# Recurrent mixers of a hybrid decoder step: sample tokens spaced over four row and column groups of TensorE, states loaded a stage ahead, head norm on ScalarE

**Profiler page.** One profiled execution on the slowest core, in us unless ns is written; L12 is line 12 of the kernel. 1 busy time (PEld: TensorE's weight loads), 2 busy tenths in 40 slices (PEclk: granted clock), 3 DMA queues, 4 the chain that ended last, 5 costly groups with the idle time before them and its releaser, 6 DMA issues. The chain is left out here.

```text
span 5176.0 us, 114243 instructions
## 1 busy us (share of the span) xinstructions
PE 4823.3 (93%) x49477; PEld 3695.2 (71%) x49477; DVE 3264.3 (63%) x6374; ACT 2189.4 (42%) x3047; POOL 691.8 (13%) x318
## 2 busy tenths in 40 slices
PE   6899999999588999999986889999999789999998
PEld 3677789985325677799964357778998467778997
DVE  3595778543444776687445249676854459577844
ACT  2575333434102773333433047534343257534343
POOL 0362000000100560000000026300000136200000
PEclk8899999999788999999997589999999799999999
DMA  2444444444154444444440134444444144444443
GB/s 89 126 159 159 146 149 148 156 166 143 44 196 144 137 161 154 150 147 151 160 157 8 57 115 167 159 147 152 144 156 163 56 135 160 159 147 149 147 158 125
DMA packets 286871, 717.72 MB, mean 139 GB/s; under 512 B 25667, under 2 KB 103188, under 8 KB 285348
## 3 DMA queue, kind: packets, MB, share of 16 engines
q1 hardware_dynamic: 286374, 710.42, 41.4%
HBM read 679.65 MB, written 30.67 MB: 137 GB/s over the span
## 5 line engine op out<-in xcount | busy, mean ns | idle before, releaser
L1493 DVE SCALAR_TENSOR_TENSOR b_lo<-raw,b_hi 128x1024 f16<-128x1024 f32 x800 | 980.2, 1225 | 894.8 <-ACT b_hi L1302 889.5
L1394 PE MATMUL ps<-x_hi,b_hi 128*128 128x320 f16 x4608 | 1272.9, 300 | 23.6 <-DVE x_lo L247 23.2
L1302 ACT ACTIVATE b_hi<-raw 128x1024 f16<-128x1024 f32 x800 | 843.1, 1054 | 1029.1 <-PE ps L1415 1029.1
L1395 PE MATMUL ps<-x_lo,b_hi 128*128 128x320 f16 x4608 | 1273.6, 300 | 0.0
L1412 PE MATMUL ps<-w_hi,b_lo 128*128 128x256 f16 x4096 | 1118.2, 273 | 0.0
L1412 PE MATMUL ps<-w_lo,b_hi 128*128 128x256 f16 x4096 | 1118.0, 273 | 0.0
L1412 PE MATMUL ps<-w_hi,b_hi 128*128 128x256 f16 x4096 | 1117.7, 273 | 0.0
L1415 PE MATMUL ps<-w_lo,b_hi 128*128 128x64 f16 x4096 | 789.3, 193 | 0.0
L1415 PE MATMUL ps<-w_hi,b_lo 128*128 128x64 f16 x4096 | 789.3, 193 | 0.0
L1415 PE MATMUL ps<-w_hi,b_hi 128*128 128x64 f16 x4096 | 789.0, 193 | 0.0
L1382 POOL TENSOR_TENSOR b_lo<-raw,b_hi 128x1024 f16<-128x1024 f32 x288 | 617.2, 2144 | 1082.7 <-ACT b_hi L1300 1082.6
(11 more groups left out here) (245 smaller groups left out, 7093.3 us busy)
## 6 DMA issues: line engine op xcount, KB each, us to landing
raw<-in_peer_uT SPq DMA_DIRECT2D x512, 512.0 KB, 3.3
raw<-in_peer_v SPq DMA_DIRECT2D x512, 512.0 KB, 3.3
raw<-in_peer_w_q SPq DMA_DIRECT2D x64, 512.0 KB, 4.0
w_in<-in_ret_w_in SPq DMA_DIRECT2D x48, 512.0 KB, 5.2
w_in<-in_sgu_w_in SPq DMA_DIRECT2D x32, 512.0 KB, 7.9
s_in<-in_state_ret SPq DMA_DIRECT2D x32, 512.0 KB, 4.3
out<-s_new SPq DMA_DIRECT2D x32, 512.0 KB, 3.0
w_in<-in_gla_w_in SPq DMA_DIRECT2D x24, 512.0 KB, 5.1
```

The costliest lines, as they stand in the source:

```text
L1302: nc.scalar.activation(b_hi[:, p], raw[:, p], ACT.Copy, scale=scale_of(n)).then_inc(s.hi, 1)
L1394: nc.tensor.matmul(dst, b_hi[:, p, k, :], x_hi[:, k, :], start=(k == 0), stop=False)
L1395: nc.tensor.matmul(dst, b_hi[:, p, k, :], x_lo[:, k, :], start=False, stop=False)
L1493: nc.vector.scalar_tensor_tensor(out=b_lo[:, p].rearrange("p k e -> p (k e)"), in0=raw[:, p].rearrange("p k e -> p (k e)"), scalar=scale_o ...
```

**Starting point.**

| | us |
|---|---|
| median of three runs | 5175.48 |
| the profiled execution | 5177.76 |
| its span, first to last instruction | 5176.0 |
| mean granted clock of TensorE | 0.946 of 2.4 GHz |

**Task.**

```python
def retention_chunk(state, qkv, log_g):       # chunks of 128 prompt tokens, or 8 sample tokens
    inner = einsum('bhtd,bhsd->bhts', q, k) * decay
    out = einsum('bhts,bhse->bhte', inner, v) + einsum('bhtd,bhde->bhte', q, state) * cross_decay
    state = exp(c * log_g) * state + einsum('bhsd,bhse->bhde', k * k_decay, v)

def gla_chunk(state, inp):                    # chunks of 64, or 8
    out = einsum('bhts,bhse->bhte', att, v) + einsum('bhtd,bhde->bhte', q * exp(b), state)
    state = exp(b_last) * state + einsum('bhsd,bhse->bhde', k * exp(b_last - b), v)

# after retention: o = (o - mean) * rsqrt(var + eps) per head; after GLA: o * rsqrt(mean(o^2) + eps)
# then (silu(g) * o) @ w_out, x = layer_norm(alpha * x + f), experts, x = layer_norm(...)
```

**Change tried.**

- The 64 sample tokens get a second layout: sequence b stands in rows 32 * (b % 4) + 8 * (b // 4) onward of a tile of 128, other rows zero. `project_in` makes such a copy of the activations on GpSimd (`spaced`), so that `v` comes out spaced; the sample scores are spread by two copies and a product with a 0/1 matrix (`place`); `qm`, `km`, `member` and `keep_s` have two copies instead of eight.
- `recurrent`: updates use 32 rows, reads of states 32 columns, four sequences side by side. Three PSUM banks for updates instead of two. The order of a head is: four sample updates, the attention products and the prompt, four sample updates, with the reads of four states behind each half. The first three updates of a head stand ahead of the transposes of the head before.
- State slots: 8 (retention) or 16 (GLA) instead of 3, allocated outside; SP loads them at the end of the preparation's constants and waits for them there. Refills wait for a group's reads.
- Head norm: one Sqrt for three tiles, the scaling on ScalarE (`Identity` with scale and bias); the gate multiplies in three pieces.
- The norm ahead of `project_in`: a Sqrt on one column first (the table); part 0 of group 0 is split before the squares, part 1 after, parts 2 and 3 after the root; for parts 2 and 3 GpSimd scales and subtracts.

```diff
+            nc.scalar.activation(warm[:], eps[:], ACT.Sqrt)                  # in squares()
...
+                    for m in range(2, PARTS):
+                        pool.wait_ge(w_sem[0][m], 16)
+                        nc.gpsimd.tensor_scalar(w_in[at], w_in[at], W_SCALE, None, ALU.mult).then_inc(s.scaled, 1)
+                    for m in range(2, PARTS):
+                        pool.wait_ge(s.w_hi, m + 1)
+                        nc.gpsimd.tensor_tensor(w_lo[at], w_in[at], w_hi[at], ALU.subtract).then_inc(s.lo_pool, 1)
                     nm.offset(pool, s)
+                if spaced:
+                    for xx, pp in ((x_hi, p_hi), (x_lo, p_lo)):
+                        nc.gpsimd.memset(pp[:], 0.0).then_inc(s.pad, 1)
+                    (four copies of 8 tokens into each group of 32)
...
+                    split(0, range(1))
                     nm.squares(act, s)
-                    split(0, range(2))
+                    split(0, range(1, 2))
                     nm.deviation(act, s)
+                    split(0, range(2, PARTS))
                     nm.high(act, s)
-                    split(0, range(2, PARTS))
...
+    def state_slots(kd):
+        return 8 if kd == 2 else 16
...
+            first = [(h, "s", b, k) for b in range(4) for k in range(kd)]
+            mid = [(h, "p", c, k) for c in range(nchunk) for k in range(kd)]
+            return first + mid + [(h, "s", b, k) for b in range(4, NB) for k in range(kd)]
...
                     for b in range(4): store(h, b)                           # SP
                     for b in range(4): refill(h, b)                          # waits s.read, 2 * h + b // 4 + 1
                     (prompt state out, then the same for b in range(4, NB))
...
+                    if n >= 3:
+                        pe.wait_ge(s.state, n - 2)
+                        g, row = c // 4, slice(32 * (c % 4), 32 * (c % 4) + 32)
+                        lhs, rhs = km[row, g, h, 128 * k:128 * k + 128], v[row, 2, ve]
+                    nc.tensor.matmul(ps[:, KV[n % 3], 0:width], lhs, rhs, start=True, stop=True).then_inc(s.kv, 1)
...
+                def from_states(h, g):
+                    for j in range(4):
+                        loaded(pe, h * NB + 4 * g + j)
+                    for k in range(kd):
+                        for j in range(4):
+                            row, n = slice(32 * j, 32 * j + 32), h * NB + 4 * g + j
+                            last = nc.tensor.matmul(ps[row, 2, 0:width], qm[:, h, k, g, row], s_in[:, n % S0, k, :],
+                                                    start=False, stop=(g == 1 and k == kd - 1), skip_group_check=True)
+                    return last.then_inc(s.read, 1)
...
+                    for u in mine[:3]:
+                        update(u)
                     if h:
                         turn(h - 1)
+                    for i in (2, 0, 1):
                         nc.tensor.matmul(ps[:, i, 0:width], att[:, h, i, :], v[:, i, ve], start=True, stop=False, ...)
+                    for u in mine[3:4 * kd]:
+                        update(u)
+                    for k in range(kd):
+                        update((h, "p", 0, k))
+                    from_states(h, 0)
+                    (for each further chunk: product with the running state, updates)
+                    for u in mine[-4 * kd:]:
+                        update(u)
+                    from_states(h, 1)
...
+                for h in range(H):                                           # VectorE
+                    for u in mine[:3]: state(u)
+                    if h:
+                        factors(h - 1)
+                        gate(h - 1)
+                    for u in mine[3:]: state(u)
+                    moments(h)
...
+                    act.wait_ge(s.rs, h + 1)                                 # ScalarE
+                    for i in range(3):
+                        nc.scalar.activation(o_n[:, i, :], ps[:, i, 0:width], ACT.Identity, scale=rs[:, h, i:i + 1],
+                                             bias=off[:, h, i:i + 1] if centre else 0.0).then_inc(s.norm, 1)
...
+                            for n in range(state_slots(2)):                  # SP, preparation
+                                load_state(sp, s_in, io["state_ret"][j], n).then_inc(s.ahead, 16)
+                            sp.wait_ge(s.ahead, 16 * state_slots(2))
...
-                            for h in range(H):
-                                for k in range(2):
-                                    (qm for eight sequences at once, 128x512 each)
+                                for g in range(2):
+                                    nc.vector.tensor_tensor(qm[:, :, k, g, :, LS * g:LS * g + LS], (q_T), (cross), ALU.mult)
-                                            for b in range(NB):
-                                                last = nc.vector.tensor_scalar(km[:, b, h, :], src, ...)
+                                            for g in range(2):
+                                                last = nc.vector.tensor_scalar(km[:, g, h, :], src,
+                                                                               keep_s[:, g, h:h + 1], None, ALU.mult)
+                            dve.wait_ge(s.placed, 1)
+                            nc.vector.tensor_copy(att[:, :, 2, :], ps[:, 4, :].rearrange("p (h t) -> p h t", h=H))
...
+                            pe.wait_ge(s.att_s, 1)
+                            nc.tensor.matmul(ps[:, 4, :], place[:], att_s[:].rearrange("p h j r -> p (h j r)"),
+                                             start=True, stop=True).then_inc(s.placed, 1)
```

More of the change, by code:

```diff
@@ L286, in norm_of_experts, with project_in @@
         return norm(layer, 1, V_SCALE * G_SCALE, sq, sd)
-    def project_in(w, jobs, layer, side=None):
+    def project_in(w, jobs, layer, side=None, spaced=False):
         units = []
@@ L644, in _ @@
                                  st_p[:, (nchunk - 1) % 2]).then_inc(s.p_out, 16)
[L645 to L651 removed]
+                    for b in range(4, NB):
+                        store(h, b)
+                    for b in range(4, NB):
+                        refill(h, b)
                 sp.wait_ge(s.p_out, 16 * H)
@@ L694, in _ @@
-                    nc.tensor.matmul(ps[0:SAMPLE, 2, 0:width], att[0:SAMPLE, h, 2, 0:SAMPLE], v[0:SAMPLE, 2, ve],
-                                     start=True, stop=False)
-                    for b in range(NB):
-                        n = h * NB + b
-                        pe.wait_ge(sin[n % S0], 16 * (n // S0 + 1))
-                        for k in range(kd):
-                            last = nc.tensor.matmul(ps[0:SAMPLE, 2, 0:width], qm[:, h, k, b, :],
-                                                    s_in[:, n % S0, k, :], start=False,
-                                                    stop=(b == NB - 1 and k == kd - 1))
-                        if b == NB - 1:
-                            last.then_inc(s.heads, 1)
+                                         stop=False, skip_group_check=True)
@@ new lines, in _ @@
+                    for u in mine[3:4 * kd]:
[3 more added lines that the diff above has]
+                    from_states(h, 0)
+                    for c in range(1, nchunk):
+                        i = chunks[c][0]
+                        pe.wait_ge(s.state, at[(h, "p", c - 1, kd - 1)] + 1)
+                        for k in range(kd):
+                            nc.tensor.matmul(ps[:, i, 0:width], qc[:, h, k, c - 1, :], st_p[:, (c - 1) % 2, k, :],
+                                             start=False, stop=(k == kd - 1), skip_group_check=True)
@@ new lines, in moments @@
+                def moments(h):
+                    dve.wait_ge(s.read, 2 * h + 2)
+                    for i in range(3):
+                        last = nc.vector.bn_stats(out=bst[:, i, :], in_=ps[:, i, 0:width])
+                    link(last)
+                    for i in range(3):
+                        last = nc.vector.bn_aggr(out=mv[:, h, i, :], in_=bst[:, i, :])
+                    link(last)
+                    if centre:
+                        ins = nc.vector.tensor_copy(ms[:, h, :], mv[:, h, :, 1])
+                    else:
+                        link(nc.vector.tensor_tensor(ms[:, h, :], mv[:, h, :, 0], mv[:, h, :, 0], ALU.mult))
+                        ins = nc.vector.tensor_tensor(ms[:, h, :], ms[:, h, :], mv[:, h, :, 1], ALU.add)
+                    ins.then_inc(s.var, 1)
@@ L1119, in gla @@
-                recurrent(1, 256, [(0, 0, 64), (0, 64, 128), (1, 0, 64), (1, 64, 128)], att, qc, qm, kp, km, dec, v, g_T,
-                          gain, False, io["state_gla"][j], out[4][j], out[5][j])
+                                    nc.vector.tensor_copy(kp[:, i, :, :], src).then_inc(s.kt_used, 1)
+                                else:
+                                    for g in range(2):
```

(6 more changed lines are left out.)

377 lines of the change are left out of this document (220 added, 157 removed).

**Outcome.** The kernel now needs 3.0% less time.

The changed kernel takes 5022.1 us in the median of four runs (5015.5 to 5029.6) against 5175.4 before (5174.9 to 5178.1): the ratio is 0.9703, with a 95% interval of 0.969 to 0.9716. It is 153 us faster, where 125 were forecast, and stands 3 us under the low end of the range, 5025. The four times stand in two groups, two near 5016 and two near 5029. Measured once more with five runs the kernel took 5030.3 (5027.1 to 5031.1), inside the range.

A forecast was written before the change was run, and what follows sets the result against it. TensorE, busy 93% of the span, bounds retention's recurrence; GLA's is the same chain at the low clock. Gains of 55 + 43 + 12.8 + 4.3 + 10.6 = 125.7 us give about 5050, range 5025 to 5100.

The forecast's parts named there:

- the input projections: Start of layers 1 and 2: earlier splits and GpSimd's subtractions shorten the first unit, 5.3 us a layer, 10.6 us.
- the preparations: Stages ahead of the recurrences: fewer masked copies and smaller products save 12.8 us in retention, 4.3 in GLA.
- retention's recurrence: Reads in four column groups, updates paced by VectorE: heads of 36.8 us against 51.4, 55 us gained.
- the first rival: Retention: the clock falls in the updates, eight take 10.3 us instead of 6.4; 28 us lost, 5078; chance 0.2.
- the 3 us set aside for changes of mode: Retention: changes between row groups, whole array and column groups cost at most 0.1 us each, 32 in all.
- the prediction's third rival: Recurrences: f32 tiles in four groups run one by one; 6 and 5 us gained, 5137; chance 0.08.
- GLA's recurrence, all at the low clock: GLA's heads take 25.3 us against 36.6, with the clock staying low throughout: 43 us gained.
- the 1 us set aside for changes of mode: GLA's recurrence: 1 us taken off the forecast gain for changes.
- The table: Input projections: the early table before the norm gives 0.7 us.
- nothing in layer 3: Layer 3's input projection gains nothing: TensorE waits for the second group's weights, behind GpSimd's memset, instead.
- no wait for `s_in`: Recurrences: states loaded ahead end 30 us before they are waited for; a wait for s_in would make the forecast wrong.
- three small gains: Rival "More": GpSimd's subtractions find gaps (6.6), clock rises during transposes (11), mode changes cost nothing (4): 5028; chance 0.1.

The follow-up runs named there:

- both in one group: The changed kernel with reads in one column group and updates in one row group, order and three banks kept: 5103.5 us.
- the variant with late states: The changed kernel with the first eight (GLA: sixteen) states loaded at the recurrence's start, not in the stage before: 5024.0 us.
- the kernel before with that edit: The kernel before, with ScalarE splitting the third and fourth part of the first weights ahead of the norm's high half: 5168.9 us, ratio 0.9986.
- the variant without GpSimd's part: The changed kernel with ScalarE and VectorE splitting all four parts of the first weights, GpSimd none; early table and first part stay: 5023.8 us.

**Why the prediction was right or wrong.**

The profiled executions differ by 150.1 us, where the sum has 125.7. Of the 24.4 us more, GLA's recurrence has 16.6, the input projections 4.2, the preparations 0.4, and 3.3 lie in the stages where nothing was forecast, 1.7 of them in the norm's sums ahead of layer 1's experts.

**Right in its main mechanism, and in size partly by luck: retention's recurrence.** Forecast 55 us, measured 54.9. Four column groups overlap almost fully (1.92 us for eight reads, forecast 1.9); VectorE paces the updates (0.85 us each, forecast 0.8). But the heads of 37.2 against 36.8 are a sum of errors of both signs. The clock falls to 0.5 near the end of the last eight updates, so the first rival is in part right: the updates still take 6.8 us and not its 10.3, but the reads behind them 3.6 us, not 1.9 (+1.7). The first seven updates take 7.0, not 5.8 (+1.2). Against that the attention matmuls, forecast at the low clock, ran for the most part at the full one (3.1, not 5.5: -2.4), and the transposes took 3.2, not 3.7. Head 0 took 30.3 us to its last read instead of 27, and the 3 us set aside for changes of mode, which no row shows, made up for it. The experiment with both in one group says more than the sum did: without packing the order and the third bank cost 8 us there, where the prediction's third rival gave them a gain of 6.

**Right: the preparations.** Retention 12.7 (forecast 12.8), GLA 4.8 (4.3). The scaling of the masked keys in retention, to set beside L876 in the earlier trace rows:

```profile
1379.31 3.23 DVE L993 TENSOR_SCALAR km<-ps,keep_s 128x256 f32<-128x256 f32 x8
1382.45 0.68 DVE L997 COPY att<-ps 128x512 f32<-128x512 f32 x1
```

12.62 became 3.23, forecast 3.1, and the added copy 0.68, forecast 0.7.

**The step that failed: "GLA's recurrence, all at the low clock", 43 us.** Measured 59.6. Two terms of different kind. The smaller: 4.8 us are the head itself, 24.0 to 24.4 us at the low clock instead of 25.3 (transposes and attention 4.0 us, not 5.3), 2.7 in three heads, 1.1 in head 0, and the 1 us set aside for changes of mode, which no row shows. The larger: 11.8 us are the clock, (24.4 - 18.3) + (24.4 - 18.7), or 10.0 by the variant with late states, whose stage of 98.7 us is all at 0.50. The prediction took 0.50 from before and carried it over to a stage with another sequence of work. TensorE's busy share would not have told it better: 0.83 before (122.84 of 148.3 us), 0.80 in a head of after at the low clock. But the forecast held a rise and a fall for retention among its rivals and for GLA neither, although it said itself that dense records are no guarantee, and so had no case for a clock that rises. That the clock is such a term is shown: the unedited recurrence took 84.0 us at a mean of 0.64, 88.7 at 0.60 and 93.4 at 0.55. What sets it is not shown. All at the low clock the profiled execution would have taken 5027.7 + 11.8 = 5039.5, an estimate from these periods.

**Also undersized, by 4 us: the input projections**, 14.8 instead of 10.6. Of layer 1's 8.8, 1.7 are chance: the sums of the norm took 4.57 us in this profile, and 6.26 or 6.27 in the other three of the same kernel and in that of before. In layer 2 it is the other way round, short sums before and long ones after, so that the 14.8 stand: 7.1 and 7.7. The table gave 0.7 as forecast. VectorE lost 2.6 us beside GpSimd in the norm's scaling, forecast 3.3:

```profile
1157.00 4.05 DVE L249 SCALAR_TENSOR_TENSOR x_T<-x_T,ln_T,sd 128x320 f32<-128x320 f32 x3
```

Three of these take 1.48 where GpSimd is idle. What the prediction had wrong is what cures the wait: it held GpSimd's two subtractions for necessary. With the norm's sums taken as equally long, the order of ScalarE's splits alone gives 8.1 us (the kernel before with that edit), the early table and the earlier first part with it 11.7 (the variant without GpSimd's part), and GpSimd's share the last 3.

**Right: nothing in layer 3** (140.6 against 140.1 us), and no wait for `s_in`. The last is less of a proof than it seemed, since without the early load there is no loss either.

**The range.** Its low end was the sum of three small gains, 22 us. GLA's clock was none of them, and is worth 10 to 12 alone. With it the profiled execution, at 5027.7, still lies inside the range; what brings the median 3 us under it are the two runs near 5016, and what they had is not known.

**What to carry to other kernels.**

Where a change gives TensorE another sequence of work, write the stage's sum at both clocks, and let the clock of before decide neither; a stage of many short waits can be a tenth longer or shorter by clock alone, and spare matmuls in waits that are there anyway can raise it. Compare such a stage over several profiles before an edit gets the credit. Small tiles in four column groups gain nearly four times in f32. For updates in row groups, count the banks first, and what stands on the engine that everyone waits for: look at the order there (here VectorE's factors behind three states, 10 us) before adding engines. Where GpSimd and VectorE meet, look first at who comes 0.1 us earlier.

**What the runs showed of the hardware.**

- GpSimd's instruction of 128x2560 elements took 4.46 us when it came 0.11 us ahead of VectorE's, and 11.05 when it came 0.16 behind: it waited for six VectorE operations in a row, each with two SBUF inputs.
- Eight f32 reads of 128x32 by 512 columns: 1.92 us in four column groups, 7.05 in one, both at 2.4 GHz.
- Less work can lower the clock: retention's mean granted clock was 0.86 before, 0.84 with reads in one column group, 0.74 as changed, 0.82 with spare matmuls. What decides it in GLA is open; head 0 was at the low clock in ten of the eleven profiles that have packed tiles and three banks.
- The same program shows GLA stages of 88.7 to 93.4 us and sums of 16 records at 4.57 us (granted clock 1.00) or 6.27 (0.73), from one execution to the next.
- With spare f16 matmuls in the waits for the norm, on top of the new order of VectorE's factors, GLA's heads 1 to 3 took 49.6 and 46.4 us in two profiles; without spare matmuls 55.4 to 71.3 in eight.
